# Every third product of the even keys, moved from VectorE to GpSimd, in a stick-breaking attention block on 8 cores

## The chip, the cores and the metric

One Trainium2 chip, all 8 cores, one program that each of them runs on its own data. The metric is the device time of the slowest core in microseconds, the median of several runs.

## The reference, cut to what matters

One layer of an encoder block on x (2 x 8192 tokens x 1024 features). The attention part is what the change touches:

```
hn = RMSNorm(x); u, q, k, v = split(hn @ W_in)        8 heads of 64
z[t,s] = q_t . k_s / 8                                 strictly causal, s < t
A[t,s] = sigmoid(z[t,s]) * prod_{s<j<t} (1 - sigmoid(z[t,j]))
y_sb   = RMSNorm per head of (A @ v)
h = x + RMSNorm(concat(pool_mixer(u), y_sb) @ W_out)
h = h + RMSNorm(sqrelu(RMSNorm(h) @ W_up) @ W_down)
h = h + sigmoid(h @ W_gate) * RMSNorm(p @ W_ple)
```

With f_j = 1 - sigmoid(z_j), the running product of f from the query back to a key is all that is needed: A is the difference of two neighbouring running products, and that difference is moved onto the values (FV holds differences of neighbouring v rows).

## The kernel before, in words

Each core has 2048 of the tokens, in 16 blocks `m` of 128 queries, and goes from m = 15 (the shortest history) to m = 0 (the longest). The keys of a block are laid out backwards in time, in chunks of 512. A **unit** is one block m, one of four head pairs `pr` and one chunk `c`: `UNITS`, 4 x (16 - m) of them in block m, 544 in all, numbered k. After the attention part comes the token part (`TPLAN`: output projection, MLP, gate), which the change doesn't touch.

A unit goes through these steps:
- `score` (TensorE, L830): z of both heads into one of two PSUM tiles Z.
- `sig` (ScalarE, L1054): f = sigmoid(-z/8), f32, into one of three buffers `fb` (tile FB).
- `scan` (VectorE, L1169, one instruction per head, 257 columns each): `tensor_tensor_scan` over pairs of keys, reading the even and the odd columns of f as two operands, multiplying both into a running product. It writes every second column of `hb` (tile HB, three buffers, f16). From the second chunk on it begins with the last value of the unit before.
- `even` (VectorE, L1175): the running products in between, one `tensor_tensor` of 128 x 2 x 256: h[2i+1] = h[2i] * f[2i], both operands in SBUF. This is "the product up to the even keys".
- `turn` (TensorE, L845): hb, read as pairs of f16 in one f32, is transposed into PSUM (PX). It waits for scan and product.
- `copy` (ScalarE, L1061) moves it to SBUF (ATS), `value` (TensorE, L862) multiplies it with FV.

The order of all this is one list, `PLAN`, made once by `make_plan`; every engine goes through the same list and emits the items that are its own. In step k the list has: turn k-2, scan k, even k-1, sig k+1, copy k-2, value k-3, score k+2, and then pieces of fill work. So the product of a unit stands behind the scans of the next. Between engines there are counting semaphores: s_f (sigmoids), s_g (scans, two per unit), s_ge (products), s_gt (turns), s_ats, s_av. The sigmoid of unit k waits for the product of unit k-3, whose FB buffer it takes; the scans of unit k wait for the turn of unit k-3, whose HB buffer they take.

The fill work of block m is the projection of the rows for block m-1 (`projections`: matmuls L711, L742, L756, L770 on TensorE, evictions L990, L997 and others on ScalarE, L1138, L1128, L1148 on VectorE), the head norms of block m+1 (`tail_items`: o_sq, o_ss, o_root, o_rb) and `side_items`. GpSimd has of it, in the same order: the loads XT<-xt (L587, each waits until TensorE has finished with the buffer), the row norms `root` (L612 a `tensor_scalar`, L615 a power, on 128 x 2), the head norms `o_root` (L626, L637, on 128 x 8), the casting copies of w_up and w_down into DRAM (`w_cast`, L641 and L644, six in each of the blocks 8 to 5), and `w_last` (loads of w_gate, L649, and of w_ple, L654; the latter waits until all pooled rows have been stored and landed). SP issues the loads of x (BIG<-xk) and the stores to yscr, and for the token part waits for all products before it loads over FB.

Of the kernel before, what the change touches and what calls it, by code (L numbers as in the profile page):

```python
# [246 lines left out]
def build_program():  # L247
# [26 lines left out]
    with contextlib.ExitStack() as st:  # L274
# [124 lines left out]
        s_z = sem("s_z")  # L399
        s_f = sem("s_f")  # L400
        s_g = sem("s_g")
        s_ge = sem("s_ge")
        s_gt = sem("s_gt")
        s_ats = sem("s_ats")
        s_av = sem("s_av")
# [35 lines left out]
        def wait_out(e, *item):  # L441

            f = FILL[item]
            e.wait_ge(s_bgo[f % 2], f // 2 + 1)

        def half_end(h):

# [22 lines left out]
        def sync_program(e0):  # L470
# [86 lines left out]
            load_yh(0)  # L557
            load_h(0)
            load_h(1)
            e.wait_ge(s_ge, N_UNITS)  # L560
            load_gain(0)
            load_gain(1)
            load_h(2)
# [15 lines left out]
        def pool_program(e0):  # L579
            e = Waiter(e0)  # L580

            def load_xt(h):
                m, top = 15 - h // 2, 1 - h % 2
                t0 = 512 * m + 256 * top
                if h >= 2:
                    e.wait_ge(s_bg, half_end(h - 2) + 1)
                e0.dma_start(out=xT[h % 2],  # L587
                             in_=xt[:, t0:t0 + 256].rearrange("(a p) t -> p a t", p=128)).then_inc(d_xt[h % 2], 16)

            load_xt(0)  # L590
            e0.dma_start(out=CST[:, :], in_=consts).then_inc(d_cst, 16)
            e0.dma_start(out=CSF[:, :], in_=steps).then_inc(d_csf, 16)
            e0.dma_start(out=WPL[:, :], in_=w_pool).then_inc(d_wpl, 16)
            e0.dma_start(out=MM[0:72, :], in_=mixers[0]).then_inc(d_mm, 16)
            e0.memset(FB[:, :], 1.0).then_inc(s_const, 1)
            e0.memset(HALF, -0.5).then_inc(s_const, 1)
            e.wait_ge(s_const, 2)
            for item in PLAN:
                kind = item[0]
                if kind == "v_mm" and item[2:] == (0, 0) and item[1] < 31:  # L600
                    load_xt(item[1] + 1)
                elif kind == "root":
                    h = item[1]
                    e.wait_ge(s_xq, 2 * h + 2)
                    if h >= 4:
                        m = 17 - h // 2
                        wait_out(e, "u", m, 1)
                        wait_out(e, "q", m)
                        wait_out(e, "rbc", m)
                    if h > 0:  # L610
                        e.wait_ge(s_root, h)
                    e0.tensor_scalar(out=TMP[:, 0:2], in0=SSQ[h % 4], scalar1=1.0 / D, scalar2=EPS,  # L612
                                     op0=ALU.mult, op1=ALU.add).then_inc(s_rt, 1)
                    e.wait_ge(s_rt, h + 1)
                    e0.tensor_tensor(out=ROOT[h % 4], in0=TMP[:, 0:2], in1=HALF[:, 0:2],  # L615
                                     op=ALU.pow).then_inc(s_root, 1)
                elif kind == "mixd" and item[1] == 15:
                    e.wait_ge(s_bg, FILL[item] + 1)
                    e0.dma_start(out=MM[0:72, :], in_=mixers[1]).then_inc(d_mm, 16)
                elif kind == "o_root":  # L620
                    m = item[1]
                    bank, out_sem, before, f = fill("o_ss", m)
                    e.wait_ge(out_sem, before + 1)
                    if m < 15:
                        e.wait_ge(s_bg, FILL[("o_rb", m + 1)] + 1)
                    e0.tensor_scalar(out=HSS, in0=HSS, scalar1=1.0, scalar2=EPS,  # L626
                                     op0=ALU.mult, op1=ALU.add).then_inc(s_ort, 1)
                    e.wait_ge(s_ort, 16 - m)
                    if m == 15:

                        e.wait_ge(d_gc, 16)
                        e0.tensor_tensor(out=HRT, in0=HSS, in1=HALF, op=ALU.pow).then_inc(s_orm, 1)
                        e.wait_ge(s_orm, 1)
                        e0.tensor_scalar(out=HRT, in0=HRT, scalar1=GC[:, 24:25], scalar2=None,
                                         op0=ALU.mult).then_inc(s_oroot, 1)
                    else:
                        e0.tensor_tensor(out=HRT, in0=HSS, in1=HALF, op=ALU.pow).then_inc(s_oroot, 1)  # L637
                elif kind == "w_cast":
                    i = item[1]
                    if i < 8:  # L640
                        e0.dma_start(out=wuscr[128 * i:128 * (i + 1), :],  # L641
                                     in_=w_up[128 * i:128 * (i + 1), :]).then_inc(d_wc, 16)
                    else:
                        e0.dma_start(out=wdscr[256 * (i - 8):256 * (i - 7), :],  # L644
                                     in_=w_down[256 * (i - 8):256 * (i - 7), :]).then_inc(d_wc, 16)
                elif kind == "w_last":
                    e.wait_ge(s_bg, half_end(31) + 1)
                    for kc in range(2):
                        e0.dma_start(out=WGT[:, kc * 4:(kc + 1) * 4, :],  # L649
                                     in_=w_gate[kc * 512:(kc + 1) * 512, :].rearrange("(c p) n -> p c n", p=128)  # L650
                                     ).then_inc(d_wgt, 16)
                    e.wait_ge(s_bg, FILL[("yp", 0)] + 1)
                    e.wait_ge(d_yp, 16 * 16)
                    e0.dma_start(out=WPLE, in_=w_ple.rearrange("(c p) n -> p c n", p=128)).then_inc(d_wple, 16)  # L654

            def load_pt(b):
                if b >= 2:
                    done(e, t_ple, "ple", b - 2)
                e0.dma_start(out=pT[b % 2], in_=pt_own[:, (15 - b) * 128:(16 - b) * 128].rearrange(
                    "(a p) t -> p a t", p=128)).then_inc(d_pt[b % 2], 16)  # L660

            load_pt(0)
            load_pt(1)
            for item in TPLAN:
                kind = item[0]
                if kind == "rt":
                    u = NTH[item]
                    ssq, mean, root = norm_cols(u)
                    e.wait_ge(t_sq, u + 1)
                    if u >= 4:  # L670
                        e.wait_ge(t_rt, u - 3)
                        if NORMS[u - 4][0] == "hid":
                            done(e, t_bf, "bf", *NORMS[u - 4])
                        else:
                            done(e, t_stt, "stt", *NORMS[u - 4])
                    e0.tensor_scalar(out=mean, in0=ssq, scalar1=1.0 / D, scalar2=EPS,
                                     op0=ALU.mult, op1=ALU.add).then_inc(t_ms, 1)
                    e.wait_ge(t_ms, u + 1)
                    e0.tensor_tensor(out=root, in0=mean, in1=HALF[:, 0:1], op=ALU.pow).then_inc(t_rt, 1)  # L679
                elif kind == "add" and item[1] == "ple" and item[2] + 2 < NM:  # L680
                    load_pt(item[2] + 2)

        def tensor_program(e0):
# [4 lines left out]
            for item in PLAN:  # L688
# [148 lines left out]
                    inst.then_inc(s_z, 1)  # L837
                elif kind == "turn":
                    k = item[1]
                    e.wait_ge(s_ge, k + 1)  # L840
                    e.wait_ge(s_g, 2 * (k + 1))
                    e.wait_ge(s_ats, k)
                    for hh in range(2):
# [100 lines left out]
        def scalar_program(e0):  # L944
            e = Waiter(e0)
            e.wait_ge(d_gc, 16)
            for item in PLAN:
# [100 lines left out]
                elif kind == "sig":  # L1048
                    k = item[1]
                    e.wait_ge(s_z, k + 1)  # L1050
                    if k == 0:
                        e.wait_ge(s_const, 2)
                    e.wait_ge(s_ge, k - 2)
                    e0.activation(out=fb[k % 3][:, :, 2:514],  # L1054
                                  in_=Z[k % 2][:, :].rearrange("p (h t) -> p h t", h=2),
                                  func=AF.Sigmoid, scale=-0.125).then_inc(s_f, 1)
                elif kind == "copy":
                    k = item[1]
                    e.wait_ge(s_gt, k + 1)
                    e.wait_ge(s_av, k - 1)  # L1060
                    e0.activation(out=ats[k % 2], in_=GT, func=AF.Copy).then_inc(s_ats, 1)  # L1061
# [48 lines left out]
        def vector_program(e0):  # L1110
# [3 lines left out]
            for item in PLAN:  # L1114
# [42 lines left out]
                elif kind == "scan":  # L1157
# [5 lines left out]
                    for hh in range(2):  # L1163
                        if c == 0:
                            init = 1.0
                        else:
# [1 line left out]
                            e.wait_ge(s_g, 2 * (k - 1) + hh + 1)  # L1168
                        e0.tensor_tensor_scan(out=h[:, hh, 0:514:2], data0=f[:, hh, 0:514:2], data1=f[:, hh, 1:514:2],  # L1169
                                              initial=init, op0=ALU.mult, op1=ALU.mult).then_inc(s_g, 1)  # L1170
                elif kind == "even":
                    k = item[1]
                    f, h = fb[k % 3], hb[k % 3]
                    e.wait_ge(s_g, 2 * (k + 1))
                    e0.tensor_tensor(out=h[:, :, 3:514:2], in0=h[:, :, 0:512:2], in1=f[:, :, 2:514:2],  # L1175
                                     op=ALU.mult).then_inc(s_ge, 1)
            for item in TPLAN:
                kind = item[0]
                if kind == "stt":
# [174 lines left out]
```

## Time and profile before

| | |
|---|---|
| median of 3 runs | 2030.63 us (2028.8 to 2034.01) |
| profiled execution | 2031.13 us |
| span of its slowest core (2) | 2029.5 us; the 8 cores 2007.0 to 2029.5 |
| mean granted TensorE clock, core 2 | 0.967 |
| TensorE busy | 1735.6 us, 86% |
| VectorE busy | 1385.0 us, 68% |
| ScalarE busy | 1249.1 us, 62% |
| GpSimd busy | 182.2 us, 9% |

The shares are averages over two parts with different limits: the attention part, to about 1350 us, and the token part behind it. The rows come from the slowest core; "idle before" is idle time of an engine just ahead of a group's instructions, with the releaser that ended it.

### The profile page before, as it was taken

Reading aid. Unit: us, or ns where it says so; the run is one execution under the profiler, and the core shown is the slowest. Engines: PE = TensorE matmul, PEld = TensorE weight load, DVE = VectorE, ACT = ScalarE, POOL = GpSimd, SP = SyncE. Lnnn points to the kernel's source line nnn. Section 1 sums busy time; section 2 is a strip of 40 time slices with the busy share of each in tenths; the row PEclk is TensorE's granted clock in tenths of the full one; section 3 lists DMA queues with packets and bytes.
Section 4 is the critical chain, followed back from the end, with each engine's and each line's share of the span. In section 5 each row is a group of like instructions: output and inputs, shape, how many; then the busy total and the mean of one; then the engine's idle time right before and its main releaser. Section 6 shows DMA issues by size and latency. Waiting matters only on the chain.

```text
span 2029.5 us, 47607 instructions; the slowest of 8 cores (2007.0 to 2029.5 us)
## 1 busy us (share of the span) xinstructions
PE 1735.6 (86%) x16649; PEld 1086.3 (54%) x16799; DVE 1385.0 (68%) x2040; ACT 1249.1 (62%) x1825; POOL 182.2 (9%) x311
## 2 busy tenths in 40 slices
PE   1889999989888898989898887747999999999996
PEld 0455655555454555554544554435666666666663
DVE  0246778889888999999999999952343343344342
ACT  2457778887777888888888888852232333233331
POOL 1111111101101010000000000000011000010100
PEclk9889999999999999999999999978999999999997
DMA  9644322329955151111101005352122232222220
GB/s 228 142 99 81 79 59 56 59 60 110 134 86 77 38 95 38 32 38 33 38 12 15 4 12 144 154 177 84 51 94 61 75 99 62 72 96 70 71 75 32
DMA packets 101861, 154.21 MB, mean 76 GB/s; under 512 B 9072, under 2 KB 79216, under 8 KB 100096
## 3 DMA queue, kind: packets, MB, share of 16 engines
q1 hardware_dynamic: 61152, 113.34, 17.0%
q0 software_dynamic: 40480, 37.82, 15.4%
q8 instruction: 143, 2.34, 0.5%
q14 instruction: 86, 0.70, 0.1%
HBM read 176.37 MB, written 29.36 MB: 101 GB/s over the span
## 4 chain that ended last, share of the span: by engine, by line
PE 50%; DVE 22%; issue 13%; ACT 6%; DMA 4%; SPq 2%; POOL 2%; DVEq 1%; ACTq 0%; POOLq 0%
DVE HB L1169 16%; PE BG L902 9%; PE Z L916 8%; PE PX L845 6%; PE BG L742 4%; PE BG L711 3%; PE PX L862 3%; PE Z L830 3%; PE PX L939 3%; PE PX L881 3%; DMA XT<-xt 2%; DVE HB L1175 2%; DVE HB L1186 2%; ACT HB L1087 2%; PE BG L770 2%
## 5 line engine op out<-in xcount | busy, mean ns | idle before, releaser
L1169 DVE TENSOR_TENSOR_SCAN HB<-FB,HB 128x257 f16<-128x257 f32 x960 | 670.2, 744 | 60.5 <-ACT FB L1054 36.3
L1054 ACT ACTIVATE FB<-Z 128x1024 f32<-128x1024 f32 x544 | 560.0, 1029 | 93.4 <-DVE HB L1175 81.4
L845 PE MATMUL PX<-IDF,HB 128*128 128x128 f32 x2176 | 346.9, 283 | 113.9 <-DVE HB L1175 63.8
L1175 DVE TENSOR_TENSOR HB<-HB,FB 128x512 f16<-128x512 f16 x544 | 395.8, 728 | 0.0
L1061 ACT ACTIVATE ATS<-PX 128x512 f32<-128x512 f32 x544 | 327.5, 602 | 84.1 <-PE PX L845 76.3
L845 PEld LDWEIGHTS PX<-IDF,HB 128*128 128x128 f32 x2176 | 244.2, 144 | 236.4 <-issue 220.7
L1108 ACT ACTIVATE ATS<-BG 128x512 f32<-128x512 f32 x128 | 76.5, 597 | 335.3 <-PE BG L902 335.3
L862 PE MATMUL PX<-ATS,BIG 128*64 128x128 f16 x4352 | 232.9, 228 | 3.1 <-ACT R L1034 2.3
L830 PE MATMUL Z<-BIG,QTB 64*128 64x512 bf16 x1088 | 215.7, 393 | 2.0 <-ACT FB L1054 1.6
L862 PEld LDWEIGHTS PX<-ATS,BIG 128*64 128x64 f16 x4352 | 142.0, 109 | 103.0 <-issue 102.9
L1222 DVE TENSOR_TENSOR UT<-ATS 128x512 bf16<-128x512 f32 x64 | 44.3, 692 | 218.8 <-ACT ATS L1108 218.8
L711 PE MATMUL BG<-WIN,XT 128*128 128x512 bf16 x457 | 129.7, 396 | 50.5 <-DMA CSF<-steps 28.7
L742 PE MATMUL BG<-XT,WIN 128*128 128x256 bf16 x1024 | 141.5, 276 | 6.1 <-ACT VV L990 4.3
L902 PEld LDWEIGHTS BG<-RBC,BIG 128*128 128x128 bf16 x2048 | 121.5, 99 | 16.6 <-issue 1.9
L902 PE MATMUL BG<-RBC,BIG 128*128 128x128 bf16 x2048 | 126.6, 221 | 1.7 <-DVE RBC L1210 1.7
L902 PEld LDWEIGHTS BG<-R,BIG 128*128 128x128 bf16 x2048 | 119.7, 98 | 15.1
L902 PE MATMUL BG<-R,BIG 128*128 128x128 bf16 x2048 | 124.8, 219 | 0.0
L916 PE MATMUL Z<-BIG,YS 128*128 128x512 bf16 x481 | 116.7, 379 | 1.6
L916 PE MATMUL Z<-BIG,UT 128*128 128x512 bf16 x464 | 113.0, 379 | 2.5
L742 PEld LDWEIGHTS BG<-XT,WIN 128*128 128x128 bf16 x1024 | 89.4, 98 | 48.1 <-issue 36.9
L711 PEld LDWEIGHTS BG<-WIN,XT 128*128 128x128 bf16 x512 | 40.4, 101 | 101.8 <-issue 78.5
L1186 DVE SCALAR_TENSOR_TENSOR HB<-PX,ST,FB 128x1024 f32<-128x1024 f32 x32 | 41.1, 1284 | 76.5 <-POOL ST L679 76.5
(105 smaller groups left out, 1636.2 us busy)
## 6 DMA issues: line engine op xcount, KB each, us to landing
BIG<-xk SPq DMA_DIRECT2D x64, 512.0 KB, 3.9
FB<-g_post SPq DMA_DIRECT2D x48, 512.0 KB, 4.4
XT<-xt POOLq DMA_DIRECT2D x32, 512.0 KB, 6.8
BIG<-w_in SPq DMA_DIRECT2D x16, 512.0 KB, 20.3
wuscr<-w_up POOLq DMA_DIRECT2D x8, 1024.0 KB, 34.8
wdscr<-w_down POOLq DMA_DIRECT2D x16, 512.0 KB, 21.0
BIG<-wuscr SPq DMA_DIRECT2D x2, 4096.0 KB, 13.1
BIG<-wdscr SPq DMA_DIRECT2D x2, 4096.0 KB, 15.4
```

What stands on the lines that cost most here:

```text
L711: inst = e0.matmul(bank[:, :], lhsT=xT[h % 2][:, kc, par:256:2], rhs=WINV[:, kc, 1536:2048], start=(kc == 0), stop=(kc == 7))
L742: inst = e0.matmul(bank[:, q * 256:(q + 1) * 256], lhsT=WINV[:, kc, 1024 + pr * 128:1024 + (pr + 1) * 128], rhs=xT[h % 2][:, kc, :], start ...
L830: inst = e0.matmul(z[:, hh * 512:(hh + 1) * 512], lhsT=QT2[m % 2][lo:hi, pr, :], rhs=KTP[pr][lo:hi, (m + c) * 512:(m + c + 1) * 512], star ...
L845: inst = e0.transpose(GT[:, (hh * 2 + j) * 128:(hh * 2 + j + 1) * 128], hw[k % 3][:, hh, 1 + 128 * j:129 + 128 * j], IDF[:, :])
L862: inst = e0.matmul(OT[lo:hi, pr * 128:(pr + 1) * 128], lhsT=FVP[pr][:, tile * 128 + lo:tile * 128 + hi], rhs=atv[k % 2][:, hh * 2 + top, : ...
L902: inst = e0.matmul(BG[r % 2][:, i * 128:(i + 1) * 128], lhsT=WUP[:, kc, (4 * q + i) * 128:(4 * q + i + 1) * 128], rhs=hnT[b % 2][:, kc, :] ...
L916: inst = e0.matmul(Z[b % 2][:, hf * 512:(hf + 1) * 512], lhsT=actT[r % 2][:, i * 128:(i + 1) * 128], rhs=WDN[:, 4 * q + i, hf * 512:(hf + ...
L1054: e0.activation(out=fb[k % 3][:, :, 2:514], in_=Z[k % 2][:, :].rearrange("p (h t) -> p h t", h=2), func=AF.Sigmoid, scale=-0.125).then_inc ...
L1061: e0.activation(out=ats[k % 2], in_=GT, func=AF.Copy).then_inc(s_ats, 1)
L1169: e0.tensor_tensor_scan(out=h[:, hh, 0:514:2], data0=f[:, hh, 0:514:2], data1=f[:, hh, 1:514:2], initial=init, op0=ALU.mult, op1=ALU.mult) ...
L1175: e0.tensor_tensor(out=h[:, :, 3:514:2], in0=h[:, :, 0:512:2], in1=f[:, :, 2:514:2], op=ALU.mult).then_inc(s_ge, 1)
L1186: e0.scalar_tensor_tensor(out=tmpC, in0=(Z[b % 2] if which == "mlp" else PX)[:, :], scalar=norm_cols(u)[2], in1=GAIN[v % 2], op0=ALU.mult, ...
```

## The change

Where the number of the unit is a multiple of 3 (182 of 544 units), the product is emitted by GpSimd, at the place of the item in the same list; the others stay on VectorE. The instruction and its operands are the same. The semaphore s_ge becomes two, one per engine, and whoever waited for product k waits for the engine that has it, through the new helper `wait_even`: TensorE ahead of a turn, ScalarE ahead of a sigmoid, SP ahead of its loads for the token part (there for both).

```diff
-        s_ge = sem("s_ge")
+        s_ge = [sem("s_gev"), sem("s_gep")]
...
+        def wait_even(e, k):
+
+            if k % 3 == 0:
+                e.wait_ge(s_ge[1], k // 3 + 1)
+            else:
+                e.wait_ge(s_ge[0], k - k // 3)
...
-            e.wait_ge(s_ge, N_UNITS)
+            wait_even(e, N_UNITS - 1)
+            wait_even(e, N_UNITS - 2)
             load_gain(0)
...
+                elif kind == "even" and item[1] % 3 == 0:
+                    k = item[1]
+                    f, h = fb[k % 3], hb[k % 3]
+                    e.wait_ge(s_g, 2 * (k + 1))
+                    e0.tensor_tensor(out=h[:, :, 3:514:2], in0=h[:, :, 0:512:2], in1=f[:, :, 2:514:2],
+                                     op=ALU.mult).then_inc(s_ge[1], 1)
                 elif kind == "mixd" and item[1] == 15:
...
                 elif kind == "turn":
                     k = item[1]
-                    e.wait_ge(s_ge, k + 1)
+                    wait_even(e, k)
                     e.wait_ge(s_g, 2 * (k + 1))
...
-                    e.wait_ge(s_ge, k - 2)
+                    if k >= 3:
+                        wait_even(e, k - 3)
                     e0.activation(out=fb[k % 3][:, :, 2:514],
...
-                elif kind == "even":
+                elif kind == "even" and item[1] % 3 != 0:
                     k = item[1]
                     f, h = fb[k % 3], hb[k % 3]
                     e.wait_ge(s_g, 2 * (k + 1))
                     e0.tensor_tensor(out=h[:, :, 3:514:2], in0=h[:, :, 0:512:2], in1=f[:, :, 2:514:2],
-                                     op=ALU.mult).then_inc(s_ge, 1)
+                                     op=ALU.mult).then_inc(s_ge[0], 1)
```

VectorE's instructions in block m = 1, before, from the head norm's L1155 on. L1169 is a pair of scans (the order names this form SCALAR_TENSOR_TENSOR, the trace TENSOR_TENSOR_SCAN), L1175 a product:

```order
L1155 TENSOR_TENSOR YS<-BG,R 128x512
L1169 SCALAR_TENSOR_TENSOR HB<-FB,HB 128x257 x2
L1175 TENSOR_TENSOR HB<-HB,FB 128x2x256
L1169 SCALAR_TENSOR_TENSOR HB<-FB,HB 128x257 x2
L1175 TENSOR_TENSOR HB<-HB,FB 128x2x256
L1169 SCALAR_TENSOR_TENSOR HB<-FB,HB 128x257 x2
L1175 TENSOR_TENSOR HB<-HB,FB 128x2x256
L1169 SCALAR_TENSOR_TENSOR HB<-FB,HB 128x257 x2
```

The same place after the change, where the lines have moved on by 15 (L1170 for L1155, L1184 for L1169, L1190 for L1175):

```order
L1170 TENSOR_TENSOR YS<-BG,R 128x512
L1184 SCALAR_TENSOR_TENSOR HB<-FB,HB 128x257 x4
L1190 TENSOR_TENSOR HB<-HB,FB 128x2x256
L1184 SCALAR_TENSOR_TENSOR HB<-FB,HB 128x257 x2
L1190 TENSOR_TENSOR HB<-HB,FB 128x2x256
L1184 SCALAR_TENSOR_TENSOR HB<-FB,HB 128x257 x4
L1190 TENSOR_TENSOR HB<-HB,FB 128x2x256
```

One product in three is gone, so that two scan pairs follow each other; nothing else on VectorE has moved.

GpSimd's instructions before, from the last load of XT in block m = 1 to the head norm in block m = 0, with `w_last` (L649, L654) between them, and the semaphores that each waits for:

```order
L587 DMA XT<-xt 128x8x256 [waits s_bg]
L626 TENSOR_SCALAR ST<-ST 128x8 [waits s_bgo1]
L637 TENSOR_TENSOR ST<-ST 128x8 [waits s_ort]
L649 DMA WIN<-w_gate 128x4x1024 [waits s_bg]
L649 DMA WIN<-w_gate 128x4x1024
L654 DMA VV<-w_ple 128x2x1024 [waits s_bg,d_yp]
L626 TENSOR_SCALAR ST<-ST 128x8 [waits s_bgo0]
L637 TENSOR_TENSOR ST<-ST 128x8 [waits s_ort]
```

And with the change (L595 for L587, L640 and L651 for L626 and L637, L663 and L668 for L649 and L654; L629 is the product):

```order
L595 DMA XT<-xt 128x8x256 [waits s_bg]
L629 TENSOR_TENSOR HB<-HB,FB 128x2x256 [waits s_g] x3
L640 TENSOR_SCALAR ST<-ST 128x8 [waits s_bgo1]
L651 TENSOR_TENSOR ST<-ST 128x8 [waits s_ort]
L629 TENSOR_TENSOR HB<-HB,FB 128x2x256 [waits s_g] x17
L663 DMA WIN<-w_gate 128x4x1024 [waits s_bg]
L663 DMA WIN<-w_gate 128x4x1024
L668 DMA VV<-w_ple 128x2x1024 [waits s_bg,d_yp]
L629 TENSOR_TENSOR HB<-HB,FB 128x2x256 [waits s_g] x2
L640 TENSOR_SCALAR ST<-ST 128x8 [waits s_bgo0]
L651 TENSOR_TENSOR ST<-ST 128x8 [waits s_ort]
```

The products stand between GpSimd's other instructions, which kept their order; each of these is now reached only when the products ahead of it are done, and the products behind a waiting one wait with it.

## Rows read from the trace of the kernel before

**Rows 1.** Busy time by stretch: PE, PEld, DVE, ACT, POOL, granted clock, DMA share, GB/s

```profile
500.00:700.00 200.00, 169.61 (x1594) 101.34 (x1602) 173.18 (x269) 156.91 (x232) 18.83 (x28) 0.94 0.61 88
100.00:700.00 600.00, 532.07 (x5010) 332.19 (x5036) 482.15 (x750) 457.42 (x701) 68.01 (x94) 0.96 0.47 80
700.00:1300.00 600.00, 519.97 (x5104) 299.50 (x5126) 586.23 (x921) 516.52 (x710) 38.75 (x45) 0.99 0.21 49
```

**Rows 2.** The same view of line L1175 alone, VectorE's products (their count in brackets)

```profile
100.00:300.00 200.00, 41.57 (x57) 0.97 0.38 81
300.00:500.00 200.00, 61.39 (x84) 0.98 0.43 70
500.00:700.00 200.00, 61.27 (x85) 0.94 0.61 88
700.00:900.00 200.00, 68.71 (x95) 0.99 0.25 49
900.00:1100.00 200.00, 72.36 (x98) 0.99 0.14 27
1100.00:1300.00 200.00, 71.89 (x101) 0.99 0.23 71
1300.00:1360.00 60.00, 18.57 (x26) 0.91 0.36 121
```

**Rows 3.** Groups by line, VectorE, 700 to 1300 us: busy us, mean ns | idle before

```profile
L1169 DVE TENSOR_TENSOR_SCAN HB<-FB,HB 128x257 f16<-128x257 f32 x543 | 379.0, 744 | 11.2 <-ACT FB L1054 7.9 <-PE PX L845 1.8 <-issue 0.2
L1175 DVE TENSOR_TENSOR HB<-HB,FB 128x512 f16<-128x512 f16 x293 | 213.0, 727 | 0.0
```

**Rows 4.** Timeline of VectorE around 1120 us: start, duration, instruction

```profile
1118.73 1.40 DVE L1169 TENSOR_TENSOR_SCAN HB<-FB,HB 128x257 f16<-128x257 f32 x2 [0.33 <-ACT FB L1054]
1120.04 0.71 DVE L1175 TENSOR_TENSOR HB<-HB,FB 128x512 f16<-128x512 f16 x1
1120.65 1.39 DVE L1169 TENSOR_TENSOR_SCAN HB<-FB,HB 128x257 f16<-128x257 f32 x2
```

**Rows 5.** Groups by line, GpSimd, 0 to 1400 us: the memset

```profile
L595 POOL MEMSET FB<- 128x3084 f32 x1 | 2.7, 2706 | 0.0
```

**Rows 6.** Single lines of GpSimd: ns min/median/max, first and last start

```profile
L612 POOL TENSOR_SCALAR ST<-ST x32: 184/193/1062, 21.5 to 1063.0; 128x2 f32<-128x2 f32 x32
...
L615 POOL TENSOR_TENSOR ST<-ST x32: 694/716/1199, 21.8 to 1064.0; 128x2 f32<-128x2 f32 x32
...
L626 POOL TENSOR_SCALAR ST<-ST x16: 192/304/732, 145.9 to 1356.4; 128x8 f32<-128x8 f32 x16
...
L637 POOL TENSOR_TENSOR ST<-ST x15: 1637/1965/2246, 178.3 to 1356.8; 128x8 f32<-128x8 f32 x15
```

**Rows 7.** Timeline of VectorE and of GpSimd around 605 us

```profile
605.31 0.73 DVE L1175 TENSOR_TENSOR HB<-HB,FB 128x512 f16<-128x512 f16 x1
...
605.32 0.73 POOL L626 TENSOR_SCALAR ST<-ST 128x8 f32<-128x8 f32 x1 [21.34 <-ACT ST L1047]
```

**Rows 8.** Timeline of VectorE and of GpSimd around 845 us

```profile
843.67 1.38 DVE L1169 TENSOR_TENSOR_SCAN HB<-FB,HB 128x257 f16<-128x257 f32 x2
844.97 0.71 DVE L1175 TENSOR_TENSOR HB<-HB,FB 128x512 f16<-128x512 f16 x1
...
844.63 1.06 POOL L612 TENSOR_SCALAR ST<-ST 128x2 f32<-128x2 f32 x1 [25.14 <-ACT BIG L962]
```

**Rows 9.** Timeline of GpSimd around 1120 us: the power of a head norm

```profile
1119.62 1.97 POOL L637 TENSOR_TENSOR ST<-ST 128x8 f32<-128x8 f32 x1
```

**Rows 10.** Groups by line, GpSimd, whole span: the loads of XT

```profile
L587 POOL DMA_DIRECT2D XT<-xt x32 | 30.1, 941 | 484.2 <-PE BG L756 200.8 <-PE BG L742 182.3 <-PE BG L731 67.0
```

**Rows 11.** Waits: who for whom, us in total, times, longest

```profile
POOL VV L654 <- DMA yscr<-VV: 13.6, 1, 13.6
```

**Rows 12.** DMA issues, 1100 to 1300 us: count, KB each, us to landing

```profile
yscr<-VV SPq DMA_DIRECT2D x1, 128.0 KB, 6.2
```

**Rows 13.** The page's costliest groups: the sigmoid on ScalarE

```profile
L1054 ACT ACTIVATE FB<-Z 128x1024 f32<-128x1024 f32 x544 | 560.0, 1029 | 93.4 <-DVE HB L1175 81.4
```

## The prediction

> **What bounds the kernel now.** I read the stages first [rows 1]. Attention runs from about 100 to 1350 us, and its units (one head pair by one block of 512 keys) come at 57, 84, 85, 95, 98 and 101 in successive stretches of 200 us [rows 2]. The reader should see two regimes. From 700 to 1300 us VectorE is busy 586 of 600 us and TensorE 520: VectorE is the bound, with 14 us idle. From 100 to 700 us VectorE is busy 482 us and TensorE 532: TensorE and waits between engines set the pace, and VectorE idles 118 us [rows 1]. After 1360 us comes the token part, which the change doesn't touch.
>
> Then VectorE's own groups from 700 to 1300 us [rows 3]: 379 us in scans and 213 in products, nearly all of its time. In the timeline of a steady unit [rows 4] a scan pair begins at 1118.73, a product at 1120.04, the next pair at 1120.65. So a pair takes 1.31 us of VectorE and a product 0.61 (less than its 0.73 busy, since neighbours overlap), 1.92 together. The product beside a pair is that of the unit before it.
>
> **What the change removes.** 182 of 544 products leave VectorE. 95 + 98 + 101 + 26 = 320 products lie behind 700 us [rows 2], a third is 107; some 75 lie ahead. Each frees 0.61 us of VectorE. If nothing else moved, the VectorE-bound part would have 107 x 0.61 = 65 us less to do.
>
> **What it adds on GpSimd.** No row shows GpSimd multiplying 512 columns. Its memset writes 3084 columns in 2706 ns, 0.88 ns each [rows 5]; its smallest arithmetic takes 184 ns for 2 columns [rows 6]. One pass of 512 at the memset's rate is 0.45 us, the low bound; the product has two inputs and an output, so three passes are 1.35 us, the high bound. I take two passes for the reading, 0.90, with the fixed 0.18: an instruction of about 1.1 us, of which about 1.0 is reading. GpSimd is busy 39 of those 600 us [rows 1] and has room for 1.1 us in each 5.8.
>
> **What decides: do these reads hold up VectorE?** The trace has one direction. A GpSimd `tensor_scalar` that takes 0.18 to 0.19 us at its shortest took 0.73 us at 605.32, beginning with a VectorE product (605.31) and ending with it (606.04), and 1.06 us at 844.63, where it sat through the end of a scan and a whole product [rows 7, 8]. Of the 32 and 16 instructions of the two such lines the longest take 1062 and 732 ns, the shortest 184 and 192 [rows 6]. So GpSimd's reads wait while VectorE reads two SBUF operands, as the scan, with FB twice, and the product do. The opposite direction can't be seen well: a power of 128x8 ran 1.97 us from 1119.62 while VectorE's instructions kept their 0.70 us [rows 4, 9], but it reads 16 values a partition and computes for the rest. The product reads 1024 values with hardly anything to compute, so I take it that the scan or product of VectorE that meets it stands still for the whole reading, 1.0 us.
>
> The Trainium skill, SBUF — State Buffer, section "Who interferes with whom", speaks against this change: a VectorE instruction with two SBUF inputs and a GpSimd instruction that reads SBUF exclude each other, and whoever has the pair keeps it for its whole instruction. By that rule the sum stands; the first half of it agrees with the 0.73 us, the "whole instruction" does not fit the power of 1.97 us, unless the pair is given back once the reads are done. GPSIMD Engine Reference, section 3.1, gives 4497 ns for a two-input add of 2048 columns; an estimate from that page is 1.12 us for 512, and the sum would then be about 13 us higher.
>
> **The sum**, against the profiled execution's 2031.13 us (the median of the runs is 2030.63, 0.5 less):
> - From 700 us: each moved product frees 0.61 and costs 1.0, net +0.39; 107 of them, +42 us. Half of the 14 us of idle time takes some of it: +35.
> - Before 700 us: 75 x 0.39 = 29 us of extra load against 118 us of idle time. The waits there come from a chain and not from load alone, so I let a third through: +10.
> - GpSimd's queue. The products now stand in plan order among its other work. Ahead of some stand the two instructions of the head norm, 0.30 + 1.97 us at the median, 15 times, the root pairs, 0.19 + 0.72 [rows 6], and the loads XT<-xt, 0.94 us of issuing each [rows 10], which also wait for TensorE. A product has time: on VectorE it ended some 2 us behind its own scans, and the sigmoid that reuses its FB buffer three units on is needed a scan pair later. About a third of the 15 meet a product at once and cost 1 us, the 60 smaller ones some tenth of a us each on the mean: +8 (nothing at least, 25 at most). Behind a late product stand the turn on TensorE and, three units on, that sigmoid on ScalarE.
> - `w_last` at the start of the last block: products 480 and on stand behind the load of w_ple, which waits until the last y rows of the pooling have landed. It waited 13.6 us before [rows 11], as GpSimd got there early; now GpSimd gets there a few units after the store was issued, and the store took 6.2 us to land beside the w_gate loads [rows 12]. With 2 us of slack: +3 (0 to 6). The XT loads, now behind a product, come up to 1.5 us later, and one is seldom the last thing waited for: +1.
> - The 24 casting copies of w_up and w_down left in bursts of six (6 in 3 us); each now has products between. That thins the DMA crowd of 500 to 700 us, where the share is 0.61 and the clock 0.94 [rows 1]: -3.
> - Semaphores (two waits for one in SP's queue, `wait_even` in the others): nothing; the waits are behind work that is later anyhow.
> Sum: 35 + 10 + 8 + 3 + 1 - 3 = +54, so **2085 us**. With the low price 0.45 the first two terms turn to -0.16 x 107 = -17 and about -2: 2021. With 1.35: +0.74 x 107 - 7 = +72 and 75 x 0.74 / 3 = +19, so 2131; with the queue's 25 as well 2148.
>
> **The rivals.**
> - Faster: GpSimd's reads slip between VectorE's words or at its seams and hold nothing. For it: the untouched 0.70 us scans beside the power [rows 4, 9]. Against: the other direction shows that the two do share something. VectorE's load falls by 0.61 / 3 = 0.20 us a unit, but TensorE is busy 520 of 600 us from 700 on, with 80 us idle [rows 1], and needs its gaps for turns that wait for ScalarE. Of 65 us I let 40 through: 1991 us. It decides if the hold is under about 0.4 us. Chance 0.15.
> - Starving: VectorE takes the reads at each seam, as at 844.63 [rows 8], and the product ends only when VectorE runs out of work. Then three units take their 3 x 1.31 + 2 x 0.61 = 5.15 us, then the product 1.1, then a sigmoid 1.03 [rows 13] with 0.4 of hand-overs: 7.7 instead of 5.76. 107 x 1.9 + 75 x 1.2 = 293: 2325 us. Against: with medians of 193 and 304 ns most waits ended within one VectorE instruction [rows 6]. Chance 0.05.
> - No change: a hold near 0.6 us pays back just what was freed, or VectorE's cost is covered by idle time more than I let it: 2031 us, chance 0.08. That the products don't leave VectorE can be ruled out: the order of its instructions shows them gone.
>
> **The numbers.** The forecast has 0.72. A measurement here can tell 0.3% (6 us) from no change. Faster by over 6 us: 0.15 of the first rival and 0.02 of the forecast's low end, 0.17; same 0.08; slower 0.75. The range takes in both prices and the queue: 2020 to 2160. It leaves out the rivals at 1991 and 2325, 0.2 together.
>
> **What would show it.** VectorE scans and products of some 1.5 to 1.8 us where a GpSimd product runs, the scans' mean rising from 744 ns to about 860; VectorE still over 95% busy from 700 us on, though with a third fewer products; GpSimd products of 1.1 us at least and often 1.5 to 2 with their wait; fewer than 95 units in 200 us. Wrong, if the scans keep 744 ns; then look for a shorter attention part with waits for PX and ScalarE. Wrong the other way, if VectorE falls under 85% and waits for FB, whose sigmoids wait for GpSimd.

## The result, and the profile after

The changed kernel takes 2059.35 us (median of 4 runs) where the kernel before, beside it, takes 2032.32: the ratio is **1.0137**, 95% interval 1.0117 to 1.0158, **slower by about 28 us**. The forecast was 2085 us, slower, with a range of 2020 to 2160. Runs in which the cores of one die were disturbed are left out of every ratio here; where only one or two others were left, their times are given instead.

The stages of the changed kernel (busy time of PE, PEld, DVE, ACT, POOL, granted clock, DMA share, GB/s), to be read against [rows 1]:

```profile
500.00:700.00 200.00, 169.12 (x1614) 101.59 (x1620) 178.30 (x243) 159.44 (x235) 66.84 (x57) 0.94 0.59 88
...
100.00:700.00 600.00, 529.43 (x5032) 331.70 (x5060) 480.02 (x676) 459.66 (x703) 191.01 (x169) 0.97 0.48 80
700.00:1300.00 600.00, 501.06 (x4957) 294.22 (x4977) 590.79 (x797) 497.63 (x690) 193.22 (x140) 0.99 0.22 43
```

A third of the products has left VectorE, and from 700 us on it is busy 591 of 600 us, more than before, with 797 instructions in place of 921. TensorE does less in the same time. The products show the pace, VectorE's (line L1190) first:

```profile
700.00:900.00 200.00, 44.91 (x63) 1.00 0.27 49
900.00:1100.00 200.00, 44.81 (x63) 0.99 0.14 25
1100.00:1300.00 200.00, 45.78 (x64) 0.97 0.25 56
```

and GpSimd's (L629) in the same stretches:

```profile
700.00:900.00 200.00, 50.79 (x31) 1.00 0.27 49
900.00:1100.00 200.00, 52.70 (x32) 0.99 0.14 25
1100.00:1300.00 200.00, 52.56 (x32) 0.97 0.25 56
```

Together 94, 95 and 96 units in 200 us, where it was 95, 98 and 101 [rows 2]. What VectorE does instead is in its groups from 700 to 1300 us, which answer to [rows 3]:

```profile
L1184 DVE TENSOR_TENSOR_SCAN HB<-FB,HB 128x257 f16<-128x257 f32 x525 | 438.6, 888 | 6.4 <-ACT FB L1069 5.3 <-PE PX L859 0.6
L1190 DVE TENSOR_TENSOR HB<-HB,FB 128x512 f16<-128x512 f16 x189 | 135.5, 717 | 0.0
L1184 DVE TENSOR_TENSOR_SCAN HB<-FB 128x257 f16<-128x257 f32 x42 | 31.8, 800 | 0.1
L1153 DVE TENSOR_TENSOR BIG<-BG,RBC 128x512 bf16<-128x512 f32 x20 | 13.4, 670 | 0.0
```

The first scans of a row were, before:

```profile
L1169 DVE TENSOR_TENSOR_SCAN HB<-FB 128x257 f16<-128x257 f32 x44 | 28.0, 684 | 0.5 <-ACT FB L1054 0.4
```

The scans' mean is 888 ns where it was 744; products (717 against 727) and evictions (670 against 682) did not get longer. But scans are not slower throughout: over the whole span (ns min/median/max) most are as before, where the median was 742, and some last two to three times as long. GpSimd's product is below them:

```profile
L1184 DVE TENSOR_TENSOR_SCAN HB<-FB,HB x960: 720/733/2187, 128.5 to 1370.8; 128x257 f16<-128x257 f32 x192
...
L629 POOL TENSOR_TENSOR HB<-HB,FB x182: 1284/1614/2162, 114.0 to 1371.6; 128x512 f16<-128x512 f16 x182
```

One such meeting in the timeline, which nearly every third unit repeats:

```profile
1171.88 0.72 DVE L1190 TENSOR_TENSOR HB<-HB,FB 128x512 f16<-128x512 f16 x1
1172.49 1.79 DVE L1184 TENSOR_TENSOR_SCAN HB<-FB,HB 128x257 f16<-128x257 f32 x1
...
1172.11 1.62 POOL L629 TENSOR_TENSOR HB<-HB,FB 128x512 f16<-128x512 f16 x1 [4.54 <-DVE HB L1184]
```

GpSimd begins at 1172.11, when the scans of its unit are done. VectorE is in a product until about 1172.5 (neighbouring records overlap by some 0.1 us), and GpSimd waits for it, so it takes 1.62 us in place of 1.28. Then it reads, and the scan that began at 1172.49 takes 1.79 us in place of 0.73: it has been **held for 1.06 us**. Where a VectorE instruction ends and the next begins is called a seam below. Over the group, (888 - 744) x 525 = 76 us and, with the first scans of a row (800 against 684 ns), (800 - 684) x 42 = 5: 81 us for 95 products, 0.85 each. (Reckoned from the undisturbed scans of this trace, 733 and 673 ns, it is 0.91; the expectations below use that figure.) Each freed 0.61.

From 100 to 700 us it is another picture: there the scans' means rose from 745 to 844 ns (370 of them) and from 682 to 765 (80), 43 us for 75 products, 0.58 each, and VectorE is busy 480 us where it was 482. Hold and freed time are equal there.

By parts, in us, read from the traces of all cores (mean over them; part 1 from the first instruction to the first scan of unit 220, part 2 to the end of the last scan, part 3 the rest):

| | part 1 | part 2 | part 3 |
|---|---|---|---|
| before | 675.2 | 660.6 | 681.6 |
| the change | 682.0 | 686.1 | 682.1 |
| memset in place of the product | 667.8 | 628.1 | 680.5 |
| one input read | 672.9 | 638.0 | 680.7 |
| every second product | 678.7 | 703.4 | 680.8 |
| every sixth product | 675.2 | 674.4 | 681.4 |
| moved from unit 220 on | 678.0 | 686.5 | 681.5 |
| moved before unit 220 | 683.4 | 660.2 | 681.7 |
| beside evictions, 82 products | 674.1 | 656.5 | 681.0 |
| 69 chosen products | 666.9 | 655.1 | 681.2 |
| in halves | 681.0 | 687.8 | 683.0 |
| f16 operands | 675.0 | 663.8 | 681.5 |

Part 2 agrees within 3 to 5 us between the cores of one run, part 1 only within 8 to 25. Two versions that move no product before unit 220 (moved from unit 220 on, and the paced one further below) have 678.0 and 671.0 in part 1 where the kernel before has 675.2, so differences of 4 us there say nothing. Between the traces of before and of the change the mean of the cores grew by 33 us, the slowest core by 27.

### The profile page after: what moved, and what is told of

Same layout as the page of the kernel before. It is cut to its first block, busy times and chain, and to the rows that moved or that the text cites. A ratio compares the mean times of both kernels' runs of the same rounds, so it can differ in the third digit from the quotient of the medians.

```text
span 2056.0 us, 47773 instructions; the slowest of 8 cores (2040.6 to 2056.0 us)
## 1 busy us (share of the span) xinstructions
PE 1731.8 (84%) x16649; PEld 1090.1 (53%) x16799; DVE 1410.0 (69%) x1858; ACT 1247.3 (61%) x1825; POOL 478.6 (23%) x493
## 4 chain that ended last, share of the span: by engine, by line
PE 48%; DVE 20%; issue 16%; ACT 6%; DMA 4%; POOL 2%; SPq 2%; DVEq 1%; ACTq 0%; POOLq 0%
DVE HB L1184 14%; PE BG L916 9%; PE Z L930 8%; PE PX L859 6%; PE BG L756 3%; PE BG L725 3%; PE PX L876 3%; PE PX L953 3%; PE Z L844 3%; PE PX L895 3%; DVE HB L1190 2%; DMA XT<-xt 2%; DVE HB L1201 2%; ACT FB L1069 2%; ACT HB L1102 2%
## 5 line engine op out<-in xcount | busy, mean ns | idle before, releaser
L1184 DVE TENSOR_TENSOR_SCAN HB<-FB,HB 128x257 f16<-128x257 f32 x960 | 787.6, 872 | 56.6 <-ACT FB L1069 37.4
L629 POOL TENSOR_TENSOR HB<-HB,FB 128x512 f16<-128x512 f16 x182 | 296.3, 1628 | 729.1 <-DVE HB L1184 729.0
L1190 DVE TENSOR_TENSOR HB<-HB,FB 128x512 f16<-128x512 f16 x362 | 260.9, 721 | 0.0
L690 POOL TENSOR_SCALAR ST<-ST 128x1 f32<-128x1 f32 x64 | 12.0, 188 | 590.7 <-ACT HB L1102 590.7
```

## The experiments

Two theories stood against each other. **Hold**: GpSimd's reads keep VectorE's instructions with two SBUF inputs standing still, and nothing else costs. **Queue**: the products come late, through GpSimd's other work and its longer instruction, and the long scans are only a sign of it.

**The products left out** on both engines:

```diff
             if k % 3 == 0:
-                e.wait_ge(s_ge[1], k // 3 + 1)
+                e.wait_ge(s_g, 2 * (k + 1))
...
-                elif kind == "even" and item[1] % 3 == 0:
...
+            e0.memset(HB[:, :], 0.5).then_inc(s_const, 1)
```

> The 182 products of every third unit are left out on both engines (HB is filled with 0.5 once at the start, so those even keys get stale running products); every wait on them becomes a wait on their scans. Theory H (hold): GpSimd's product costs time only because VectorE's scans and products, which read two SBUF operands, stand still while it reads; per moved product from 700 us on it costs 0.91 us of hold and frees 0.61. Then leaving it out shows the freed 0.61 alone: of 107 x 0.61 = 65 us TensorE lets 35 to 50 through, so 1980 to 2000 us, and scans back at 744 ns. Theory Q (queue): the cost is that GpSimd delivers late, through its other work and its own 1.3 to 1.6 us; it expects the same of this run, so it is the base line for the next two.

Ratio 0.982 (0.978 to 0.9859), 36 us faster. The scans' mean was 744 ns, as before the change.

**A memset at the product's place:**

```diff
-                    e0.tensor_tensor(out=h[:, :, 3:514:2], in0=h[:, :, 0:512:2], in1=f[:, :, 2:514:2],
-                                     op=ALU.mult).then_inc(s_ge[1], 1)
+                    e0.memset(h[:, :, 3:514:2], 0.5).then_inc(s_ge[1], 1)
```

> As the changed kernel, but GpSimd writes 0.5 to the same 512 columns of HB (a memset, no operand read) in place of the product; the even keys of those units so get a constant. Waits and places in the queues are those of the changed kernel. Theory H: no reads, no hold: within 10 us of the run with the product left out (1980 to 2005 us), scans at 744 ns. Theory Q: the place in the queue is what costs, the instruction is shorter by about 0.8 us; at least half of the loss stays: 2035 to 2050 us. A third, that writing holds VectorE as well: scans some 850 ns where they meet, 2010 to 2030 us.

Ratio 0.9796 (0.9766 to 0.9827), no slower than with nothing there. Its timeline, VectorE and GpSimd:

```profile
1123.33 0.72 DVE L1189 TENSOR_TENSOR HB<-HB,FB 128x512 f16<-128x512 f16 x1
1123.95 0.74 DVE L1183 TENSOR_TENSOR_SCAN HB<-FB,HB 128x257 f16<-128x257 f32 x1
...
1123.54 0.68 POOL L629 MEMSET HB<- 128x512 f16 x1 [4.63 <-DVE HB L1183]
```

The memset writes the same 512 columns across the seam, neither waits, and the scan keeps 0.74 us. The queue's places and waits are those of the change. So this writing costs VectorE nothing, the place in the queue costs nothing that can be measured with an instruction this short, and the queue theory has no share of its own left but the product's length.

**One input read:**

```diff
-                    e0.tensor_tensor(out=h[:, :, 3:514:2], in0=h[:, :, 0:512:2], in1=f[:, :, 2:514:2],
-                                     op=ALU.mult).then_inc(s_ge[1], 1)
+                    e0.tensor_scalar(out=h[:, :, 3:514:2], in0=h[:, :, 0:512:2], scalar1=0.5, scalar2=None,
+                                     op0=ALU.mult).then_inc(s_ge[1], 1)
```

> As the changed kernel, but GpSimd's instruction reads one operand: a tensor_scalar that halves the columns of HB (f is left out of the product). Theory H: the hold lasts as long as the instruction reads, so about half, 0.45 to 0.55 us against 1.05; a moved product then frees more than it costs (-0.1 us), and the time is 2010 to 2030 us. Theory Q: the delivery is 0.5 us earlier only: 2045 to 2055 us. If one read slips between VectorE's own, scans keep 744 ns and the time is that of the memset.

Ratio 0.9869 (0.9842 to 0.9895), 27 us faster, below the 2010 to 2030 us that I had expected. The timeline says why:

```profile
996.51 0.73 DVE L1190 TENSOR_TENSOR HB<-HB,FB 128x512 f16<-128x512 f16 x1
997.13 1.09 DVE L1184 TENSOR_TENSOR_SCAN HB<-FB,HB 128x257 f16<-128x257 f32 x1
...
996.76 1.96 POOL L629 TENSOR_SCALAR HB<-HB 128x512 f16<-128x512 f16 x1 [3.58 <-DVE HB L1184]
```

This instruction is longer than the product (1.96 us, at least 1.64 where it waits for nothing) and comes later than the product does, yet it holds the scan for 0.36 us only, and the scan ends at 998.22 while GpSimd goes on to 998.72. It decides both questions: a later delivery with a shorter hold is faster, so queue falls as the cause of the loss; and the hold does not last as long as GpSimd's instruction. That it lasts while GpSimd reads is the reading that fits (one input 0.36 us, none 0); the trace doesn't show the reads themselves.

**Every second product** (`k % 2 == 0` for `k % 3 == 0`, with counts to match):

> Every second product moved, 272 in place of 182. Theory H: the loss grows with the count, 1.5 x 27 = 40 us: 2065 to 2080 us. Theory Q: GpSimd has 3.8 us for each and is busy 1.6 of them, so late deliveries pile up: 2090 us and more, with waits of ScalarE and TensorE for GpSimd over 50 us.

Ratio 1.0228 (1.0202 to 1.0253), 2071 us: the loss grows with the count. ScalarE and TensorE waited for GpSimd's products 5.7 + 7.4 us in all.

**Every sixth** (`k % 6 == 0`):

> Every sixth product moved, 91 in place of 182. The hold theory, after 0.8 us of hold for each of 182: half of the loss, +10 to +18 us over the kernel before. If the loss were a change of the whole pipeline's rhythm (any product late breaks it), more than two thirds of it stay, +20 us or more.

Ratio 1.0074 (1.0047 to 1.0101), +15 us: half the products, half the loss, 14 us of it in part 2.

**By place**, `k % 3 == 0 and k >= 220`, and `k % 3 == 0 and k < 220`:

> Every third product moved, but only in units 220 to 543 (blocks m = 5 to 0), 108 of them, where VectorE is the bound. In the trace of the change each held VectorE for 0.91 us there and freed 0.61: +0.30 x 108 = 32 us, less the idle time that takes some of it: +20 to +30 us over the kernel before, nearly all of the loss. If the loss sits in the early part (queue, loads, head norms that come more often there), this has +5 to +15.

Ratio 1.0146 (1.0116 to 1.0175), +30 us, of which the table shows 26 in part 2.

> The other half: moved only in units 0 to 219, 74 products. There each held VectorE for 0.65 us on the mean in the trace of the change, 0.04 more than it freed, and VectorE has idle time: -3 to +6 us. The forecast's own terms for this part were +10 and most of the +8 of the queue: +12 to +18 would bear them out.

Ratio 1.0034 (1.0011 to 1.0057), +7 us, just over what I expected, and about half of what the forecast's terms for it come to. The two halves add up to 37 us where the change as a whole lost 28; the intervals, 4 to 6 us to either side of each, leave that open.

**Beside evictions.** The products moved are those of units whose scans VectorE follows up with an eviction from PSUM before the next scans:

```diff
+        elif item[0] == "k_mm_out" or item[0] == "q_out" or item[0] == "o_y":
+            if k is not None:
+                out.add(k)
...
-                elif kind == "even" and item[1] % 3 == 0:
+                elif kind == "even" and item[1] in MOVED:
```

> 82 products moved, of those units whose scans are followed on VectorE by an eviction from PSUM (keys, queries or head norm, one SBUF operand at most) before the next scans; 32 of them from unit 220 on. In the trace of the change such evictions kept their 0.67 us beside GpSimd's reading and the hold that was left for the next scan was 0.45 us: less than the 0.61 freed. Hold theory: -0.15 x 32 from the bound part, and some more early: 3 to 12 us faster than before. If what matters is only that GpSimd reads, whatever VectorE does beside it: 82 / 182 of the loss, +12 us.

Ratio 0.9962 (0.9936 to 0.9988), **8 us faster than the kernel before**. Every sixth product, 91 of them, cost 15 us; these 82, chosen by what VectorE does beside them, gain. Part 2 shows 4 us of the gain.

**Chosen products**, the set of 69 written out in place of the rule:

> The 69 of the 82 units of the last version whose product held VectorE for under 0.56 us in its trace; the 13 others (14.4 us of hold in sum, against 13 x 0.61 = 7.9 us freed) go back to VectorE. Hold theory: 6.5 us less load, of which 1 to 5 us show: 0.991 to 0.997 of the kernel before. If the gain of the last version came from something else than the balance of hold and freed time, this is no faster than it.

Ratio **0.9922** (0.9896 to 0.9948), 16 us faster than the kernel before. Its timeline at one of them:

```profile
944.88 0.73 DVE L1199 TENSOR_TENSOR HB<-HB,FB 128x512 f16<-128x512 f16 x1
945.49 0.69 DVE L1162 TENSOR_TENSOR BIG<-BG,RBC 128x512 bf16<-128x512 f32 x1
946.08 1.21 DVE L1193 TENSOR_TENSOR_SCAN HB<-FB,HB 128x257 f16<-128x257 f32 x1
...
945.13 1.61 POOL L638 TENSOR_TENSOR HB<-HB,FB 128x512 f16<-128x512 f16 x1 [33.17 <-DVE HB L1193]
```

The eviction reads PSUM and one SBUF tile. It runs its 0.69 us through GpSimd's reading, and only what is left of that, 0.48 us, falls on the next scan, less than the 0.61 freed. Against the kernel before each, this version gains 8 us more than the one with 82 products, where 1 to 5 were expected. But the two intervals overlap and 7 of the 8 us are in part 1, so it is not shown that putting the 13 back gained anything.

**Halves**, one instruction per head (and twice the count in `wait_even`):

```diff
-                    e.wait_ge(s_g, 2 * (k + 1))
-                    e0.tensor_tensor(out=h[:, :, 3:514:2], in0=h[:, :, 0:512:2], in1=f[:, :, 2:514:2],
+                    for hh in range(2):
+                        e.wait_ge(s_g, 2 * k + hh + 1)
+                        e0.tensor_tensor(out=h[:, hh, 3:514:2], in0=h[:, hh, 0:512:2], in1=f[:, hh, 2:514:2],
```

> Every third product moved as in the change, but as two instructions of 256 columns, one per head, the first of which may start once its own head is scanned. If the hold goes by the values read, each half holds for about 0.5 us, 1.05 in sum, and the time is that of the change: 2050 to 2065 us. If each instruction has a fixed share of the hold (0.2 us or more), or both halves catch a VectorE instruction at its seam with time lost around it: 2070 to 2090 us.

Ratio 1.0148 (1.0103 to 1.0194), as the change. The timeline:

```profile
1154.71 1.22 DVE L1191 TENSOR_TENSOR HB<-HB,FB 128x512 f16<-128x512 f16 x1
1155.82 1.23 DVE L1185 TENSOR_TENSOR_SCAN HB<-FB,HB 128x257 f16<-128x257 f32 x1
...
1154.29 2.21 POOL L630 TENSOR_TENSOR HB<-HB,FB 128x256 f16<-128x256 f16 x2 [4.34 <-DVE HB L1185]
```

Two instructions of VectorE are held for 0.5 us each in place of one for 1.06: half the values, half the hold, and no fixed part to speak of. The first of them is a product: it is held as a scan is.

**f16 operands** (`in1=h[:, :, 2:514:2]` for f):

> As the change, but the second operand of GpSimd's product is HB's f16 in place of FB's f32 (so f is left out of the product). If the hold goes by bytes, it falls from 1.05 to about 0.7 us; if by elements, it stays at 1.05 and the instruction at 1.28 us and more. One look, for the durations in the trace.

One time: 2027.2 us, where the kernel before had 2024.8 to 2044.8 beside it, nine of eleven runs under 2031.4.

```profile
1006.90 1.54 DVE L1184 TENSOR_TENSOR_SCAN HB<-FB,HB 128x257 f16<-128x257 f32 x1
...
1006.53 1.36 POOL L629 TENSOR_TENSOR HB<-HB 128x512 f16<-128x512 f16 x1 [4.18 <-DVE HB L1184]
```

The hold is 1.54 - 0.73 = 0.81 us, neither the 0.7 of bytes nor the 1.05 of elements. So a quarter of the change's hold hangs on its second operand, which here is f16 instead of f32, but also lies in another tile (HB for FB); which of the two matters, and by what rule, is open.

The runs can now be set in a row by the mean hold of one moved product from 700 us on (the scans' means against 744 and 684 ns): memset 0, one input 0.23, f16 operands 0.60, the change 0.85 us. The times are 41 and 27 us faster than before, about the same, and 28 us slower. GpSimd's instruction lasts 0.68, 1.95, 1.36 and 1.61 us at the median: the time follows the hold, not the length of the instruction.

**Paced, nothing moved.** In the kernel before, GpSimd only waits where the change has the product:

```diff
+                elif kind == "even" and item[1] % 3 == 0:
+                    e.wait_ge(s_g, 2 * (item[1] + 1))
```

> The kernel before with one thing of the change: GpSimd waits for the scans of every third unit at the place where the change has the product, and does nothing there. So its loads, norms and casting copies are paced as in the change, and all products stay on VectorE. The forecast's terms for this pacing were +3 and +1 (w_last, XT) and -3 (casts thinned out), +1 in sum, and part of the +8 of the queue. If pacing costs or saves by itself, the time moves by 3 us or more, in the first part of the attention stage (units 0 to 219); the changed kernel's first part is 7 us longer than before, that of the version with 69 chosen products 8 us shorter. Hold theory: pacing is worth -4 to +2 us, and the +7 is hold and late products.

Two times, 2023.2 and 2027.2 us, against 2022.7 to 2031.5 for the kernel before on that chip; its part 1 is 671.0, part 2 660.2. They show no cost of pacing. Whether pacing gains 4 us in part 1 they can't tell.

## Why the prediction was right, and where its sizes were off

- **The bound** was read rightly: the loss sits where VectorE was the bound, +25.5 us of it in part 2 and nothing in part 3.
- **The step that decides**, that GpSimd's reads hold VectorE as VectorE's hold GpSimd, held, though the trace of before had shown one direction only and the forecast went to the other by argument. The low end of its condition is shown too: with no hold the kernel is at 0.9796, 41 us faster, and the first rival, which had 40 us for that case, was wrong by its condition and not by its price.
- **What was to be seen**: scans of 1.5 to 1.8 us where they meet a product (1.79), VectorE over 95% busy (98%), products of GpSimd over 1.1 us and at 1.6 with their wait: there. The scans' mean rose to 888 and not 860 ns, and the units fell to 94, 95 and 96 and not all below 95. The starving rival did not come: GpSimd's longest product took 2.16 us, so it never waited more than 0.9.
- **The hold**: taken as 1.0 us, it is 1.06 where a scan meets it, but 0.85 on the mean from 700 us on, as some products fall beside evictions or idle time. The term was (1.0 - 0.61) x 107 - 7 = +35; with 0.85 it is 26 (with 0.91 it is 32) less some idle time, of which 14 us became 9, and part 2 measured +25.5. The product itself was put at 1.1 us and takes 1.28, 1.61 with its usual wait. That the price came so near was partly luck: it was built from passes at the memset's rate, and by the same reckoning an instruction with one input, one pass of 0.45 and the fixed 0.18, takes 0.63 us where it took 1.64.
- **Before unit 220** the forecast had +10 of hold, and the larger part of the queue's +8. The change's part 1 is 7 us longer and the run with only these products moved is at 1.0034, 7 us: the two terms together were about twice too large. The +10 was mis-sized at its root: it was a third of 29 us of extra load, and VectorE had no extra load there (480 us busy against 482, a hold of 0.58 for the 0.61 freed).
- **The queue**, +8: ScalarE waited for GpSimd's products 7.0 us in 5 waits and TensorE 8.0 in 4, in all of the span; the memset run, with the same places and waits, is no slower than with nothing there. I had counted how often a product stands behind a head norm, but not that its turn comes two steps behind its scans, and two scan pairs (2.6 us) are longer than a head norm (2.3). Of these waits 9.7 us in 5 fall before unit 220, 5.4 in 4 behind. So from unit 220 on the term is small. Before it, the 7 us can be late products or holds that fall on the chain of waits; the one-input run, with 12.8 us of such waits there and less hold, has 672.9 us in part 1, which speaks against late products alone, but within the scatter of part 1 this stays open.
- **w_last**, +3, cost nothing; the product ahead of it, the two w_gate loads and the w_ple load left GpSimd without a wait between them:

```profile
1234.96 1.62 POOL L629 TENSOR_TENSOR HB<-HB,FB 128x512 f16<-128x512 f16 x1 [4.53 <-DVE HB L1184]
1236.53 1.60 POOL L663 DMA_DIRECT2D WIN<-w_gate  x2
1238.11 0.73 POOL L668 DMA_DIRECT2D VV<-w_ple  x1
```

  What w_ple had waited 13.6 us for [rows 11] had landed by then. The casting copies, -3, did thin out (a copy of w_down landed in 21.0 us at the median before and in 5.9 after, from 440 to 740 us), and nothing shows what that is worth.
- **The rule of the Trainium skill** (SBUF — State Buffer, "Who interferes with whom", and for the whole instruction "SBUF: two separate sides"): that the two exclude each other agrees with the hold of 1.06 us and with the memset, which only writes and holds nothing. That the holder keeps the pair for its whole instruction does not: a GpSimd instruction of 1.96 us let the scan go after 0.36. For this product the difference is small, 1.06 of 1.28 us, which is why the sum by that rule came out on the right side.
- In sum +54 was forecast and +28 measured. By parts it is 9 us too much for the hold from 700 us on and some 12 for the early part, the queue and w_last; the other 5 are the difference between the mean of the cores (+33) and the slowest one.

## What to carry to other kernels

On an engine that is the bound, moving work pays only if the engine it goes to doesn't take the same time back through a shared path; here GpSimd's product took 1.06 us from VectorE to free 0.61. Before giving work to GpSimd, look at what VectorE runs beside it: beside instructions with two SBUF inputs the move cost 1.4%, at 69 places chosen beside evictions from PSUM the same instruction gained 0.8%. When a trace shows engine A waiting for B at its reads, expect that B may wait for A too, and size it by what A reads rather than by how long its instruction lasts.

## What the runs showed of the hardware

- Two-input reading by GpSimd of 2 x 512 columns holds a VectorE scan for 1.06 us (f16 from HB and f32 from FB) or 0.81 (both f16, from HB), one-input reading of 512 f16 columns for 0.36, a memset of them for 0. Two inputs of 256 columns hold a scan or a product for 0.5 us.
- A GpSimd `tensor_scalar` of 512 columns took at least 1.64 us, longer than the two-input `tensor_tensor`, 1.28 (both f16: 1.04), and a memset of them 0.68.
- When both want to read, the one that waits mostly gets in at the other's next seam: GpSimd waited 0.34 us for VectorE's product and then VectorE's scan, already begun, waited for GpSimd. Of 182 products 13 took over 1.7 us: at 1084.71 one sat through VectorE's product and the scan behind it, 2.16 us in all, though it had begun before that scan.
- A VectorE eviction that reads PSUM and one SBUF tile keeps its 0.69 us beside GpSimd's reading.
